# Half of the first MLP's down projection as three float32r products, with another weight ring and other mixer orders

### What is the reference?

```python
SEQ, D_MODEL, D_FF, DEPTH = 512, 1024, 4096, 2
h = x
for i in range(DEPTH):
    hn = rmsnorm(h, norm_mix[i])
    mix = gated_deltanet(...) if i % 2 == 0 else swa_sinks(...)
    h = h + mix
    hn = rmsnorm(h, norm_mlp[i])
    h = h + jnp.square(jax.nn.relu(hn @ mlp_w_up[i])) @ mlp_w_down[i]   # first of these: changed
    gate = jax.nn.sigmoid(rmsnorm(h, norm_ple[i]) @ ple_w_gate[i])
    h = h + (p[i] @ ple_w_proj[i]) * gate
return rmsnorm(h, norm_final)
```

### What does the change do?

The second down piece of each group of the first MLP is split into a high part (wHiDown, one buffer) and a low part in place, the squares Y likewise into YH and YL, and TensorE takes three float32r products for it. The ring keeps 18 slots, but 8 of them lie outside the mixer's memory instead of 5; low parts of the mixer's weights go in place; several tiles (h, pp, pT, aX, gate tiles) move, and with them the place of their loads. In the mixer, the scaling of the decayed keys stands later on ScalarE, GpSimd's convolution of q stands elsewhere in the last two steps, and in the last step the block inverse begins earlier on VectorE.

```diff
-RAW_DN = 5
-
-
-RAW_MORE = 13
+RAW_DN = 8
+
+FREE_FIRST = RAW_DN - 2
+
+
+RAW_MORE = 10
 RAW = RAW_DN + RAW_MORE
-PARTS_SLOTS = [RAW_DN + i for i in range(7)]
-TAPS_K_SLOT, TAPS_V_SLOT = RAW_DN + 7, RAW_DN + 8
-LAST_SLOTS = [RAW_DN + i for i in range(9, 13)]
-
-FIRST_RING = N_MLP[0] - 1
-RING = [TAPS_K_SLOT] + PARTS_SLOTS + [0, 1, TAPS_V_SLOT, 2, 3, 4] + LAST_SLOTS
+PARTS_SLOTS = [RAW_DN + i for i in range(5)]
+TAPS_K_SLOT, TAPS_V_SLOT = RAW_DN + 6, RAW_DN + 7
+LAST_SLOTS = [RAW_DN + 5, RAW_DN + 8, RAW_DN + 9]
+
+FIRST_RING = N_MLP[0]
+RING = [TAPS_K_SLOT, 5, 6] + PARTS_SLOTS + [7, 0, TAPS_V_SLOT, 1, 2, 3] + LAST_SLOTS + [4]
...
+            elif FREE_FIRST <= slot < RAW_DN:
+                sp.wait_ge(tile_done, AHEAD)
+                sp.wait_ge(x_lo, KT)
+                sp.wait_ge(x_last, 1)
...
-            nc.scalar.copy(wHL[:, part_slot(j), 0], part_source(j, 0, D)).then_inc(part_hi, 1)
+            nc.scalar.copy(wH[:, j % NS], part_source(j, 0, D)).then_inc(part_hi, 1)
...
-            nc.vector.tensor_tensor(w[:, 1, 0:D // 2], part_source(j, 0, D // 2), w[:, 0, 0:D // 2].bitcast(F32), ALU.subtract).then_inc(part_lo, 1)
+            nc.vector.tensor_tensor(part_source(j, 0, D // 2, low_raw), part_source(j, 0, D // 2), wH[:, j % NS, 0:D // 2].bitcast(F32), ALU.subtract).then_inc(part_lo, 1)
...
-                if a == 1:
-                    sp.dma_start(h[:], x_own).then_inc(h_in, 16)
+                if a == HEADS_A - 1:
+
+                    sp.wait_ge(decM_ok, HEADS_A)
                     sp.dma_start(pT[:], p_own).then_inc(pT_in, 16)
                 blocks_sp(sp, a)
             for n in range(STEP_LOADS[HEADS_A], FIRST_WIDE + DN_WIDE):
                 load_piece(sp, n)
-
-
-        STEP_LOADS = [RAW_DN] + [2 * i + 3 for i in range(1, HEADS_A)] + [FIRST_RING + 1]
+                if RAW_SLOT[n] == RAW_DN - 1:
+                    sp.wait_ge(tile_done, len(ORDER))
+                    sp.dma_start(h[:], x_own).then_inc(h_in, 16)
+
+
+        STEP_LOADS = [FREE_FIRST] + [2 * i + 6 for i in range(1, HEADS_A)] + [FIRST_RING + 2]
...
+            act.wait_ge(decM_ok, HEADS_A)
             nc.scalar.copy(pp[:, c, :], bank[c]).then_inc(pp_ok, 1)
...
+        def decayed_keys_act(act, h):
             per_tile(lambda t: nc.scalar.activation(kDec[h % 3][:, t, :], bank[BW][:, rng(t)], ACT.Copy,
                                                     scale=gate[:, h, ED_, t:t + 1])).then_inc(kd_ok, 1)
...
+            if p is not None:
+                decayed_keys_act(act, p)
             if a is not None and a != HEADS_A - 1:
...
+            if a == HEADS_A - 1:
+                pairs_inverse()
+                blocks_inverse(2)
             advance(1)
             residual(2)
             if a == HEADS_A - 1:
 
                 grown(0)
-                pairs_inverse()
-                blocks_inverse(2)
...
+                if a == HEADS_A - 1:
+                    conv_q_pool(pool, a - 1)
...
-            if a is not None:
+            if a is not None and a != HEADS_A - 2:
...
+        def down_index(g):
+            return 3 * g + 2 if g + 1 < GROUPS else 3 * g
...
+        def down_hi_act(act, g):
+            n = down_piece(0, g, 1)
+            landed(act, n)
+            if g:
+                half_done(act, down_piece(0, g - 1, 1), 1)
+            for c in range(2):
+                last = nc.scalar.copy(wHiDown[:, c * D:(c + 1) * D], raw(n)[:, c * D:(c + 1) * D])
+            last.then_inc(part_hi, 1)
+
+        def down_lo_dve(dve, g):
+            n = down_piece(0, g, 1)
+            dve.wait_ge(part_hi, PARTED + down_index(g) + 1)
+            nc.vector.tensor_tensor(low_raw(n)[:, 0:LO], raw(n)[:, 0:LO], wHiDown[:, 0:LO].bitcast(F32), ALU.subtract).then_inc(part_lo, 1)
+
+        def down_lo_pool(pool, g):
+            n = down_piece(0, g, 1)
+            pool.wait_ge(part_hi, PARTED + down_index(g) + 1)
+            nc.gpsimd.tensor_tensor(low_raw(n)[:, LO:], raw(n)[:, LO:], wHiDown[:, LO:].bitcast(F32), ALU.subtract).then_inc(part_lo2, 1)
+
+
+        def y_hi_act(act, g):
+            if g:
+                half_done(act, down_piece(0, g - 1, 1), 1)
+            act.drain()
+            nc.scalar.copy(YH[:], Y[:, g % 2, 2:4, :]).then_inc(x_hi, 1)
+
+        def y_lo_dve(dve, g):
+            dve.wait_ge(x_hi, KT + g + 2)
+            nc.vector.tensor_tensor(YL[:], Y[:, g % 2, 2:4, :], YH[:].bitcast(F32), ALU.subtract).then_inc(x_lo, 1)
...
+        def down_parts_pe(pe, g):
+            n = down_piece(0, g, 1)
+            last = g == GROUPS - 1
+            pe.wait_ge(part_lo, PARTED + down_index(g) + 1)
+            pe.wait_ge(x_lo, KT + g + 2)
+            order = [(e, c) for c in range(2) for e in range(2)] if last else [(e, c) for e in range(2) for c in range(2)]
+            if last:
+                pe.wait_ge(part_lo2, PARTED + down_index(g) + 1)
+            for e, c in order:
+                w = slice(e * D + c * S, e * D + (c + 1) * S)
+                if not last and e * D + c * S == LO:
+                    pe.wait_ge(part_lo2, PARTED + down_index(g) + 1)
+                mm = product(bank[ACC[c]], YH[:, e, :], YL[:, e, :], wHiDown[:, w], low_raw(n)[:, w], False, last and e == 1)
+                if last and e == 1:
+                    mm.then_inc(tile_done, 1)
+            if not last:
+                mm.then_inc(tile_done, 2)
...
+            if i == 0 and half:
+                down_parts_pe(pe, g)
+                return
...
+                    down_lo_dve(dve, g)
+                    y_lo_dve(dve, g)
...
+                    down_hi_act(act, g)
                     y_free(act, i, g)
                     nc.scalar.activation(Y[:, g % 2].rearrange("p k t -> p (k t)"), bank[HT[g % 2]], ACT.Square).then_inc(y_in, 1)
+                    y_hi_act(act, g)
...
+                down_lo_pool(pool, g - 1)
+            down_lo_pool(pool, GROUPS - 1)
```

More of the change, by code:

```diff
@@ L135, in hybrid_trunk @@
         mixed = sb("mixed", [P, HEADS_A, P])
-        h = sb("h", [P, D])
         with ExitStack() as same_place:
             lowRaw = same_place.enter_context(nc.sbuf_tensor("lowRaw", [P, RAW_DN, PW], F32R))
+        with ExitStack() as same_place:
+            same_place.enter_context(nc.sbuf_tensor("firstRaw", [P, FREE_FIRST, PW], F32))
+            aX = same_place.enter_context(nc.sbuf_tensor("aX", [P, KT, S], F32))
         wRaw = sb("wRaw", [P, RAW_DN, PW])
@@ L150, in hybrid_trunk @@
         normW = colsA[:, 7 * KT:7 * KT + 1]
-        pT = sb("pT", [P, DEPTH, 2, P])
-        pp = sb("pp", [P, 2, S])
         pT_in = sem("pT_in")
@@ L167, in hybrid_trunk @@
         more = []
+        lowMore = []
         def raw(n):
@@ L195, in plain, with part_source, low_raw @@
             return nc.tensor.matmul(o, x, w, start=first, stop=last)
-        def part_slot(j):
-            return (j + NS - 1) % NS
-        def part_source(j, a, b):
+        def part_source(j, a, b, source=raw):
             s_ = PLACE[SPLITS[j]]
             c = (s_ % 2) * D
-            return raw(s_ // 2)[:, c + a:c + b]
+            return source(s_ // 2)[:, c + a:c + b]
+        def low_raw(n):
+            slot = RAW_SLOT[n]
+            return lowRaw[:, slot, :] if slot < RAW_DN else lowMore[0][slot - RAW_DN][:]
         def split_hi_act(act, h, kind):
@@ L219, in split_lo_dve @@
             dve.wait_ge(part_hi, j + 1)
-            w = wHL[:, part_slot(j)]
-            nc.vector.tensor_tensor(w[:, 1, 0:D // 2], part_source(j, 0, D // 2), w[:, 0, 0:D // 2].bitcast(F32), ALU.subtract).then_inc(part_lo, 1)
+            nc.vector.tensor_tensor(part_source(j, 0, D // 2, low_raw), part_source(j, 0, D // 2), wH[:, j % NS, 0:D // 2].bitcast(F32), ALU.subtract).then_inc(part_lo, 1)
         def split_lo_pool(pool, h, kind):
@@ L225, in split_lo_pool @@
             pool.wait_ge(part_hi, j + 1)
-            w = wHL[:, part_slot(j)]
-            nc.gpsimd.tensor_tensor(w[:, 1, D // 2:], part_source(j, D // 2, D), w[:, 0, D // 2:].bitcast(F32), ALU.subtract).then_inc(part_lo2, 1)
+            nc.gpsimd.tensor_tensor(part_source(j, D // 2, D, low_raw), part_source(j, D // 2, D), wH[:, j % NS, D // 2:].bitcast(F32), ALU.subtract).then_inc(part_lo2, 1)
         def product(o, wh, wl, xh, xl, first, last):
@@ L247, in hybrid_trunk @@
         aH, aL = sbd("aH", [P, KT, S], F32R), sbd("aL", [P, KT, S], F32R)
-        with ExitStack() as first_mem:
-            aX = first_mem.enter_context(nc.sbuf_tensor("aX", [P, KT, S], F32))
-        wHL = sbd("wHL", [P, NS, 2, D], F32R)
+        wH = sbd("wH", [P, NS, D], F32R)
+        vSc = sbd("vSc", [P, 2, NT, P])
         tapsK, tapsV = sbd("tapsK", [P, CONV, S]), sbd("tapsV", [P, CONV, S])
-        work = sbd("work", [P, 10, S])
-        xTok = [work[:, 2 * t:2 * t + 2, :].rearrange("p a b -> p (a b)") for t in range(NT)]
+        work = sbd("work", [P, 7, S])
+        tapsQ = sbd("tapsQ", [P, CONV, P])
+        aQ = sbd("aQ", [P, KT, S - Q0])
+        gdw = sbd("gdw", [P, 3, S])
```

(51 more changed lines are left out.)

### What did one profiled run look like?

How to read it: one execution, slowest core, us unless ns; L and a number is a source line. 1 busy time by engine, 2 the same in 40 slices (tenths; PEclk the granted TensorE clock), 3 DMA queues, 4 the chain that set the end, 5 groups by cost and what they waited for, 6 DMA issues and landing times.

```text
span 555.0 us, 8281 instructions; the slowest of 8 cores (547.6 to 555.0 us)
## 1 busy us (share of the span) xinstructions
PE 497.7 (90%) x2952; PEld 319.7 (58%) x2952; DVE 256.4 (46%) x590; ACT 197.3 (36%) x477; POOL 198.8 (36%) x268
## 2 busy tenths in 40 slices
PE   0999879999999999897999999999998968999982
PEld 0657658787878787765665666666443323444430
DVE  0644858776767676764345433333114342110134
ACT  5648334464546454523115333431012042000022
POOL 3436558475757574705014544443002000000000
PEclk9999898999999999998999999999999968999987
DMA  8900054616161615176999999999999999999930
GB/s 191 341 33 23 6 135 147 165 36 163 37 163 37 162 39 160 44 202 171 288 313 322 332 336 337 339 324 343 325 284 310 328 335 324 335 337 327 333 149 19
DMA packets 58456, 119.26 MB, mean 215 GB/s; under 512 B 26096, under 2 KB 30576, under 8 KB 58416
## 3 DMA queue, kind: packets, MB, share of 16 engines
q1 hardware_dynamic: 58416, 118.73, 69.7%
HBM read 115.57 MB, written 3.15 MB: 214 GB/s over the span
## 4 chain that ended last, share of the span: by engine, by line
issue 37%; PE 36%; DVE 9%; POOL 4%; DMA 4%; POOLq 4%; ACT 3%; DVEq 2%; SPq 1%; ACTq 0%
PE psum L195 11%; PE psum L233 4%; PE psum L231 4%; PE psum L232 4%; DVE terms L1349 3%; DVEq L1351 2%; PE psum L995 2%; PE psum L1092 2%; PE psum L1004 1%; PE psum L1069 1%; DMA lowBlk<-low_blocks 1%; PE psum L1110 1%; DMA inv_blocks<-blk 1%; PE psum L980 1%; PE psum L1015 1%
## 5 line engine op out<-in xcount | busy, mean ns | idle before, releaser
L195 PE MATMUL psum<-wRawMore,X 128*64 128x512 f32 (+1 forms) x184 | 63.5, 596 | 0.0
L195 PE MATMUL psum<-wRawMore,Y 128*64 128x512 f32 (+1 forms) x200 | 63.0, 595 | 0.0
L1736 POOL TENSOR_TENSOR rs<-ms,small 128x1 f32<-128x1 f32 (+1 forms) x6 | 3.3, 546 | 164.4 <-DVE ms L1729 164.4
L231 PE MATMUL psum<-aH,wHL 128*128 128x512 f32 x104 | 47.1, 453 | 2.0 <-DVE wHL L221 2.0
L864 POOL TENSOR_TENSOR tapsK<-tapsK 128x511 f32<-128x511 f32 (+2 forms) x24 | 31.1, 1307 | 41.8 <-ACT tapsK L837 40.6
L195 PEld LDWEIGHTS psum<-wRawMore,Y 128*64 128x64 f32 (+1 forms) x200 | 25.8, 158 | 32.5 <-issue 29.8
L864 POOL TENSOR_TENSOR tapsV<-tapsV 128x511 f32<-128x511 f32 (+2 forms) x24 | 34.4, 1446 | 25.1 <-ACT tapsV L837 24.0
L233 PE MATMUL psum<-aL,wHL 128*128 128x512 f32 x104 | 41.8, 402 | 0.0
L232 PE MATMUL psum<-aH,wHL 128*128 128x512 f32 x104 | 41.7, 401 | 0.0
L195 PEld LDWEIGHTS psum<-wRawMore,X 128*64 128x64 f32 (+1 forms) x184 | 22.9, 155 | 31.7 <-issue 30.8
L1667 POOL TENSOR_TENSOR lowRawMore<-wRawMore,wHi 128x512 fp32r<-128x512 f32 x10 | 28.0, 2817 | 24.6 <-ACT wHi L1656 24.6
(11 more groups left out here) (301 smaller groups left out, 1044.6 us busy)
## 6 DMA issues: line engine op xcount, KB each, us to landing
wRawMore<-in_panels SPq DMA_DIRECT2D x122, 512.0 KB, 17.4
wRaw<-in_panels SPq DMA_DIRECT2D x86, 512.0 KB, 11.6
work<-in_x SPq DMA_DIRECT2D x4, 512.0 KB, 6.2
low_blocks<-work SPq DMA_DIRECT2D x8, 256.0 KB, 2.3
xScaled<-inv_blocks SPq DMA_DIRECT2D x16, 64.0 KB, 2.8
inv<-inv_blocks SPq DMA_DIRECT2D x16, 64.0 KB, 2.9
inv_blocks<-blk SPq DMA_DIRECT2D x16, 32.0 KB, 1.9
h<-in_x_own SPq DMA_DIRECT2D x1, 512.0 KB, 12.3
```

Of the source, the lines that this page charges most:

```text
L195: return nc.tensor.matmul(o, x, w, start=first, stop=last)
L231: nc.tensor.matmul(o, wh, xh, start=first, stop=False)
```

### How fast was the old version?

| what | us |
|---|---|
| device time, median of 3 (lowest, highest) | 560.29 (557.94, 585.75) |
| the profiled execution's own time | 557.0 |
| span of that execution's slowest core (core 2) | 555.0 |
| PE busy in the span | 497.7 (90%) |
| DVE / ACT / POOL busy | 256.4 / 197.3 / 198.8 |
| read from HBM | 115.57 MB |

### What did the forecast say?

It took TensorE to set the first MLP's pace, with the DMA queues as full beside it; 560.3 us less 2.1 (first MLP) and 2 (mixer) gave 556 us, between 549 and 563.

### Did it help?

Faster: a run takes 0.8% less time than it did.

The changed kernel took 553.63 us (median of 6, 552.69 to 555.24) against 559.12 us; the ratio is 0.992, with a 95% interval of 0.990 to 0.995. It is 0.8% faster, well inside 2%. The profiled execution took 553.5 us, its slowest core (core 4) spanned 551.8 us; before it was 557.0 and 555.0.

What follows compares the result with a forecast made beforehand.

Steps and rivals of the forecast that it cites:

- its term: First MLP: the split saves 4.8 us on TensorE, less a 2.7 us idle, a gain of 2.1 us.
- TensorE sets the pace of the first MLP, and three float32r products are shorter than a plain f32 piece: First MLP: groups at about 12.8 us; 2.84 us replaces 3.43, saving 0.6 us a group, 4.8 in all.
- The casts and subtractions of seven groups: First MLP: added ScalarE, VectorE and GpSimd work hides in seven groups; ScalarE under 8 us of 12, GpSimd 8.4.
- The last group idles for 2.7 us behind its own cast: First MLP, last group: the down cast waits for the single high buffer, the square behind it; TensorE idles 2.7 us.
- The ring counts for nothing, since TensorE waits for no weight: Before the mixer ends: three more pieces, 3 MB or some 9 us of DMA, counted as no gain.
- The new orders in the mixer give 2 us: Last mixer steps: the last block inverse starts earlier, counted as 2 us of gain.
- the wait: Last mixer steps: TensorE waited 2.6 us for the last block inverse.

### Why was the prediction right, and which of its steps failed?

The forecast was 556 us, a small gain made of 2.1 us in the first MLP and 2 us in the mixer. 553.6 us was measured, a gain of 0.8%. The main cause is the split of the second down pieces: with them put back to plain f32 alone, the kernel ran at 1.000 (0.996 to 1.004) of the old time instead of 0.992, and its cores spanned 4.1 ± 0.6 us more. So the split was worth about twice its term, and the rest of the change gave no clear gain in time. That the sum came out is in part luck.

- **TensorE sets the pace of the first MLP, and three float32r products are shorter than a plain f32 piece.** Right: a group went from 12.80 to 12.17 us, 0.63 us less, where 0.6 was counted from two timeline starts. The casts and subtractions of seven groups hid, as TensorE showed no other wait there; so did the cast and the subtraction of the squares (0.4 and 1.1 us a group), which the prediction did not count.
- **The last group idles for 2.7 us behind its own cast.** Right: 2.63 us, released by the square. Leaving the split out of that group alone removed the idle, took the first MLP from 102.7 to 100.4 us and made the cores 1.9 ± 0.7 us shorter. What the step missed is the clock: behind the idle the granted clock fell on some cores (to 0.61 over 4 us on one), the next piece took 5.40 us instead of 3.70, and the first MLP then took 104.1 to 104.4 us, on one core 105.8.
- **The ring counts for nothing, since TensorE waits for no weight.** This step failed. Ring and layout changed alone, with the down pieces and the mixer orders as before, shortened the mean core by 2 to 3 us, and the last mixer stretch took 46.4 us on eight cores of one profile and on seven of another, instead of 49.7. How is read from the traces, as no run put the old ring back alone: the early loads are issued by 236.7 us instead of 244 to 246 us (one core), the last head's block write lands in 1.8 to 2.6 us instead of 2.6 to 4.8 (with the old orders), TensorE's wait for the inverse mostly goes, and its clock mostly no longer falls there (granted 0.84 before and 1.00 with ring, layout and split, on one core). Part of it is open: on three cores of the changed kernel the write took 3.1 to 3.5 us with nothing on the DMA ahead of it.
- **The new orders in the mixer give 2 us.** This step failed too: the wait was read rightly, but its end was put down to the wrong part. With the old orders back and the rest kept, the stretch was still 46.7 us and the ratio 0.987 (0.984 to 0.991), not higher than with the new ones. The two errors stood for the same 2 to 3 us of the last mixer stretch, and cancelled by luck.
- **Not in the sum: what the mixer lost.** Starting the last block inverse earlier put VectorE in front of a small transfer that had not come back: it waited 1.4 to 3.8 us for it, with the old orders back 0 to 0.3. So the new orders moved a wait more than they removed one, and in the last step the slowest cores took 34.9 us from the seventh head's copy to the last mixer product, where 32.2 was the most before. Up to that product the changed cores took 239.2 to 250.5 us, the old ones 240.4 to 244.8; some also came late out of the first mixer step, which the old orders do not change (next section but one). As the slowest core sets the time, this fits what was measured without the split: with ring, layout and orders changed but the down pieces plain, the cores were 1.9 us shorter in the mean, and the time was not clearly shorter.
- **Not settled:** the split is worth some 4 us of a core's span, and the first MLP shows 1.3 to 2.65. Most of the surplus stands behind the second MLP's end, where the clock fell less often: with every group, or all but the last, split, 31 of the 36 cores compared (five profiles) took 19.4 to 19.7 us there, with plain pieces 6 of 20 (three profiles); the others took 20.8 to 22.5. But splitting only four groups shortened the cores by just 1.2 ± 1.1 us. Why the clock falls less often there was not shown.

### What carries over to other kernels?

A deeper prefetch can pay where no engine waits for the prefetched data: look at which small transfers share the queues with it when a chain of dependent steps needs them. A step moved ahead on an engine that works in order can meet its own input too early: look at what it will wait for there, and at what stands behind it. When one buffer is reused by every step, look at the last step by itself; there is no other work left to hide behind, and here that cost 2.6 us, half of the 5.0 us that eight groups gained. Price an idle of TensorE with the clock that follows it, not by its length alone.

### What did the runs show of the hardware that was not expected?

The same idle cost differently from core to core. Ahead of the last group's down products TensorE idled 2.63 us on every core of the changed kernel, and the clock fell on four of eight in one profile and on two of eight in another. The page "TensorE: Matmul & The Clock Gate" of the Trainium skill says in "What's actually happening" that the gate's observation is "free-running": it does not start with the kernel. The traces agree in so far as equal idles met a fall on some cores only.

Two cores of the changed kernel show VectorE and GpSimd in each other's way behind a late transfer. VectorE's timeline, core 1 and core 4, its first operations on the block that comes back through HBM:

```profile
52.55 0.16 DVE L1340 COPY blk<-lowBlk 32x8 f32<-32x8 f32 x1 [3.69 <-DMA lowBlk<-low_blocks]
52.79 0.25 DVE L1358 TENSOR_TENSOR terms<-lowBlk,blk 32x16 f32<-32x16 f32 x2
```
```profile
57.07 1.12 DVE L1340 COPY blk<-lowBlk 32x8 f32<-32x8 f32 x1 [5.83 <-DMA lowBlk<-low_blocks]
58.26 2.42 DVE L1358 TENSOR_TENSOR terms<-lowBlk,blk 32x16 f32<-32x16 f32 x2
```

GpSimd's timeline of core 4 at that time:

```profile
56.86 1.31 POOL L228 TENSOR_TENSOR lowRaw<-wRaw,wH 128x512 fp32r<-128x512 f32 x1 [3.28 <-ACT wH L218]
58.12 3.97 POOL L871 TENSOR_TENSOR tapsV<-tapsV 128x511 f32<-128x511 f32 x3
```

VectorE waited 2.1 us longer on core 4, and the block then came while GpSimd was in one subtraction and three operations behind it; the copy took 1.12 us instead of 0.16 and the next two operations 2.42 instead of 0.25, each ending about where one of GpSimd's ended. The page "SBUF — State Buffer" of the Trainium skill, "Who interferes with whom", says that of VectorE and GpSimd the side that issues first gets the shared port pair for its whole instruction and the other fully blocks; the trace agrees.

This explains only part of how far the two cores drift apart. Core 4 was 2.4 us behind before the wait and 4.5 behind it. Core 1 met GpSimd a few operations later (a pair that takes 0.41 us on core 4 took 2.34), so that at the end of the block's operations core 4 was 5.5 us behind. The last mixer product came at 250.5 us on core 4 and at 239.2 on core 1, 11.3 apart: almost 5 us of that were added in the last step, where VectorE waited 3.7 us for its transfer on core 4 and 1.4 on core 1.
